# Experts' rows added into two sums in memory by the scatters, and gate and up weights issued ahead of the previous block's down weights

### What is the reference?

```python
def moe_ffn(h, ...):                       # 512 tokens, 64 experts, 8 chosen per token
    scores = sigmoid(t @ w_router)
    _, idx = top_k(masked, 8)              # within the 4 best of 8 groups
    gate = sel / sum(sel) * 2.5
    ...                                    # for each expert, its tokens xb:
    yb = (silu(xb @ we_gate[e]) * (xb @ we_up[e])) @ we_down[e]
    routed = segment_sum(yb * gate, token) # 8 rows per token
    shared = (silu(t @ ws_gate) * (t @ ws_up)) @ ws_down
    return routed + shared

x = x + gt2 * rmsnorm(moe_ffn(h, ...), norm_ffn_post)
```

### What was edited?

In routing, two memory tensors of 512 rows (`sums`) take the place of `expert_rows`. One is cleared; the shared expert's result is written to the other. The third table value (the rank) and its scan go. The scatter of an even block adds to the first sum, that of an odd block to the second, by token number. SyncE loads gate and up of block b, then down of block b-1, and later `x1`, into a buffer of its own, before the last blocks. The closing stage reads the two sums, adds them on VectorE, and finishes a tile after the next tile's additions.

```diff
 # routing, SyncE
+            sp.wait_ge(s_zero, 1)
+            for t in range(NT):
+                for half in range(2):
+                    sp.dma_start(moe.sums[1][t * P:(t + 1) * P, half * N:half * N + N], nothing).then_inc(s_clear, 16)
             for b in range(moe.RING):
                 moe.load_gate_up(sp, b, b)
-                moe.load_down(sp, b, b)
+                if b < moe.RING - 1:
+                    moe.load_down(sp, b, b)
+            for t in range(NT):
+                sp.wait_ge(s_dnA, 2 * t + 2)
+                sp.dma_start(moe.sums[0][t * P:(t + 1) * P, :], shared[:, t, :]).then_inc(moe.s_base, 16)
+            sp.wait_ge(s_clear, 16 * 2 * NT)
 # routing, VectorE
-            link(V.tensor_tensor_scan(rank..., resets..., sel..., 0.0, ALU.mult, ALU.add))
-            link(V.tensor_tensor(rank[:, :, :], rank[:, :, :], sel[:, :, :], ALU.subtract))
-            for t in range(NT):
-                link.sign(V.tensor_scalar(values[:, t * NE:(t + 1) * NE, 2], rank[:, t, :], tokf[:, 2, t:t + 1], None, ALU.add))
 # expert loop, SyncE
-            with sp.Fori(1, NE // RING) as turn:
-                for u in range(RING):
-                    sp.wait_ge(s_gu, RING * turn + (u - RING + 1))
-                    moe.load_gate_up(sp, RING * turn + u, u)
-                    sp.wait_ge(s_y, RING * turn + (u - RING + 1))
-                    moe.load_down(sp, RING * turn + u, u)
+            def weights(b, u):
+                sp.wait_ge(s_gu, b + (1 - RING))
+                moe.load_gate_up(sp, b, u)
+                if not (isinstance(b, int) and b == RING):
+                    sp.wait_ge(s_y, b - RING)
+                moe.load_down(sp, b - 1, (u - 1) % RING)
+            for u in range(RING):
+                weights(RING + u, u)
+            with sp.Fori(2, NE // RING) as turn:
+                for u in range(RING):
+                    weights(RING * turn + u, u)
+            sp.wait_ge(s_y, NE - RING)
+            moe.load_down(sp, NE - 1, (NE - 1) % RING)
+            sp.wait_ge(moe.s_base, 16 * NT)
+            sp.dma_start(moe.x1[:, :, :], keep.x1_dram...).then_inc(moe.s_x1, 16)
...
-            sp.wait_ge(s_y, count)
-            sp.dma_start(moe.x1[:, :, :], keep.x1_dram...).then_inc(s_x1, 16)
-            sp.wait_ge(s_x1, 16)
 # expert loop, GpSimd
-                pool.indirect_dma_start(moe.rows, bass.IndirectOffsetOnAxis(row_ids[:, u % 4, 0:1], 0), y[:, u % 2, :], None,
-                                        bounds_check=last_row, oob_is_err=False).then_inc(s_out[u % 2], 16)
+                pool.indirect_dma_start(moe.sums[u % 2], bass.IndirectOffsetOnAxis(targets[:, u % 4, 0:1], 0), y[:, u % 2, :], None,
+                                        bounds_check=last_token, oob_is_err=False, compute_op=ALU.add).then_inc(s_out[u % 2], 16)
 # closing stage, SyncE
-            for t in range(LAST):
-                sp.dma_start(rows[:, t, 0:H, :], expert_rows[t][:, 0:H, :]).then_inc(s_pe_in[t], 16)
-                sp.dma_start(rows[:, t, H:TOPK, :], expert_rows[t][:, H:TOPK, :]).then_inc(s_dve_in[t], 16)
...
+            for t in range(NT):
+                for i in range(2):
+                    sp.dma_start(halves[:, i, t, :], moe.sums[i][t * P:(t + 1) * P, :]).then_inc(s_in[t], 16)
 # closing stage, TensorE: all of it goes (it added shared and four rows)
 # closing stage, VectorE
-                V.tensor_tensor(y[:, t, cols(half)], rows[:, t, H, cols(half)], bank[2 * t + half][:, :], ALU.add).then_inc(s_y, 1)
+                V.tensor_tensor(y[:, t, cols(half)], halves[:, 0, t, cols(half)], halves[:, 1, t, cols(half)], ALU.add).then_inc(s_y, 1)
...
+            for t in range(NT):
+                dve.wait_ge(s_in[t], 32)
                 for half in range(2):
                     add(t, half)
                 for half in range(2):
                     gated(t, half)
-                finish(t)
+                if t:
+                    finish(t - 1)
+            finish(NT - 1)
```

More of the change, by code:

```diff
@@ L1535 @@
 MAXB = NE + S * TOPK // P - 1
-NO_TOKEN, NO_ROW = 8 * S, 16 * S * TOPK
+NO_TOKEN = 8 * S
 BIG = 1e30
@@ L1569, in route @@
         wsd, wr, g8 = old(2, D), old(KD, NE), old(NT, NG, 8)
-        scores, biased, sel, gated, left, rank, resets = (old(NT, NE) for _ in range(7))
+        scores, biased, sel, gated, left = (old(NT, NE) for _ in range(5))
         gs, top4, top8 = (m.sb(n, [P, NT, 8]) for n in ("gs", "top4", "top8"))
@@ L1573, in route @@
         gmask = m.sb("gmask", [P, NT, NG])
+        shared, nothing = moe.x1, old(N)
         total, over = m.sb("total", [P, NT]), m.sb("over", [P, NT])
-        toki, tokf, pi, pf = m.sb("toki", [P, NT], I32), m.sb("tokf", [P, 3, NT]), m.sb("pi", [P, 1], I32), m.sb("pf", [P, 1])
+        toki, tokf, pi, pf = m.sb("toki", [P, NT], I32), m.sb("tokf", [P, 2, NT]), m.sb("pi", [P, 1], I32), m.sb("pf", [P, 1])
         iota_i = m.sb("iota_i", [P, S], I32)
-        values = m.sb("table_values", [P, NT * NE, 3])
+        values = m.sb("table_values", [P, NT * NE, 2])
         colf, before = m.sb("colf4", [P, P]), m.sb("before", [P, P])
@@ L1583, in route @@
         s_h, s_wr, s_ws = [m.sem(f"p4_h2_{t}_in") for t in range(NT)], m.sem("p4_router_in"), m.sem("p4_shared_in")
-        s_io = m.sem("p4_iotas")
+        s_io, s_zero, s_clear = m.sem("p4_iotas"), m.sem("p4_nothing"), m.sem("p4_sums_cleared")
         s_t, s_tA, s_tV = m.sem("p4_h2_turned"), m.sem("p4_h2T_by_scalar"), m.sem("p4_h2T_by_vector")
@@ L1612, in _ @@
             pool.iota(iota_i[:, :], [[1, S]], base=0, channel_multiplier=0).then_inc(s_io, 1)
[L1613 to L1617, removed]
+            pool.memset(moe.offsets[:, :], float(NO_TOKEN)).then_inc(s_io, 1)
+            pool.memset(nothing, 0.0).then_inc(s_zero, 1)
         @block.scalar
@@ L1645, in _ @@
                 for half in range(2):
-                    act.activation(moe.shared[:, t, half * N:half * N + N], bank[6 + half][:, :], ACT.Copy).then_inc(s_dnA, 1)
+                    act.activation(shared[:, t, half * N:half * N + N], bank[6 + half][:, :], ACT.Copy).then_inc(s_dnA, 1)
         @block.tensor
@@ L1731, in hidden @@
                 V.tensor_tensor(gu[:, t % 2, :], sig[:, t % 2, :], bank[4 + t % 2][:, DE:2 * DE], ALU.mult).then_inc(s_sV, 1)
-            dve.wait_ge(s_io, 7)
+            dve.wait_ge(s_io, 4)
             link.sign(V.tensor_copy(tokf[:, 0, :], toki[:, :]))
@@ L1739, in _ @@
             link.sign(V.tensor_scalar(tokf[:, 1, :], tokf[:, 0, :], float(-NO_TOKEN), None, ALU.add))
-            link.sign(V.tensor_scalar(tokf[:, 2, :], tokf[:, 0, :], float(TOPK), float(-NO_ROW), ALU.mult, ALU.add))
             for t in range(NT):
@@ L1786, in _ @@
                 link.sign(V.tensor_scalar(values[:, t * NE:(t + 1) * NE, 1], sel[:, t, :], 0.0, tokf[:, 1, t:t + 1], ALU.mult, ALU.add))
-            link(V.tensor_tensor_scan(rank[:, :, :].rearrange("p t e -> p (t e)"), resets[:, :, :].rearrange("p t e -> p (t e)"),
-                                      sel[:, :, :].rearrange("p t e -> p (t e)"), 0.0, ALU.mult, ALU.add))
-            link(V.tensor_tensor(rank[:, :, :], rank[:, :, :], sel[:, :, :], ALU.subtract))
-            for t in range(NT):
-                link.sign(V.tensor_scalar(values[:, t * NE:(t + 1) * NE, 2], rank[:, t, :], tokf[:, 2, t:t + 1], None, ALU.add))
             link.wait()
@@ L1838, in plan_experts @@
         raw = Memory(nc, first_use)
[L1839 to L1842, removed]
+        gate_up = [raw.sb(f"gate_up{i}", [P, 2, KD, DE]) for i in range(moe.RING)]
+    low = [m.sb(f"gate_up_low{i}", [P, 2, KD, DE], F32R) for i in range(moe.RING)]
+    moe.gate_up, moe.low = gate_up, low
     moe.down = m.sb("down_ring", [P, moe.RING, 2, D])
     moe.place = m.sb("place", [P, NT, NE])
-    moe.parts = m.sb("table_parts", [P, NT, NE, 3, 3], BF16)
+    moe.parts = m.sb("table_parts", [P, NT, NE, 2, 3], BF16)
     moe.iota = m.sb("iota", [P, S])
@@ L1849, in plan_experts @@
     moe.n_blocks = m.sb("n_blocks", [1, 1], I32)
-    moe.offsets = m.sb("offsets", [P, 2])
+    moe.offsets = m.sb("no_token", [P, 1])
     moe.s_gate_up = [m.sem(f"expert_gate_up{i}_in") for i in range(moe.RING)]
     moe.s_down = [m.sem(f"expert_down{i}_in") for i in range(moe.RING)]
-    moe.rows = nc.dram_tensor("expert_rows", (S * TOPK, D), F32, kind="Internal").ap()
+    moe.sums = [nc.dram_tensor(f"expert_sums{i}", (S, D), F32, kind="Internal").ap() for i in range(2)]
     halves = [w["we_gate"][0].rearrange("e (p k) n -> e p k n", k=KD), w["we_up"][0].rearrange("e (p k) n -> e p k n", k=KD)]
@@ L1879, in experts @@
         hot = m.sb("hot", [P, 2, NT, P], BF16)
-        column = m.sb("column", [P, 2, NT, 9], BF16)
-        number = m.sb("number", [P, 4, 3])
+        column = m.sb("column", [P, 2, NT, 6], BF16)
+        number = m.sb("number", [P, 4, 2])
         tokens = m.sb("tokens", [P, 4, 1], U32)
-        row_ids = m.sb("row_ids", [P, 4, 1], U32)
+        targets = m.sb("targets", [P, 4, 1], U32)
```

(73 more changed lines are left out.)

### What does the profiler show before the change?

How to read it: one execution, slowest core, us unless ns; L and a number is a source line. 1 busy time by engine, 2 the same in 40 slices (tenths; PEclk the granted TensorE clock), 3 DMA queues, 4 the chain that set the end, 5 groups by cost and what they waited for, 6 DMA issues and landing times. The chain is left out here.

```text
span 1508.0 us, 18807 instructions
## 1 busy us (share of the span) xinstructions
PE 1352.0 (90%) x5795; PEld 926.9 (61%) x5795; DVE 1045.0 (69%) x1646; ACT 613.3 (41%) x928; POOL 344.7 (23%) x350
## 2 busy tenths in 40 slices
PE   6799999965589799869699999999999999999947
PEld 3577676723589544344476777777777777776713
DVE  4539999959833252325688887887888888888617
ACT  3322222142123211211465565665665665655502
POOL 0344324133000000000223232232232333232200
PEclk9799999876699899979799999999999999999969
DMA  8343534110000440094289999989999988999358
GB/s 305 144 148 131 202 133 146 49 70 0 1 1 1 168 167 14 28 355 196 78 330 346 364 352 347 359 349 347 365 384 368 356 343 348 361 351 338 143 212 352
DMA packets 85841, 341.34 MB, mean 226 GB/s; under 512 B 16983, under 2 KB 20241, under 8 KB 58661
## 3 DMA queue, kind: packets, MB, share of 16 engines
q1 hardware_dynamic: 65976, 307.07, 53.2%
q0 software_dynamic: 19584, 33.60, 6.2%
q10 hardware_dynamic: 236, 0.09, 0.0%
HBM read 334.40 MB, written 44.04 MB: 251 GB/s over the span
## 5 line engine op out<-in xcount | busy, mean ns | idle before, releaser
L2144 DVE TENSOR_TENSOR gate_up_low<-gate_up,gate_up_high 128x1024 fp32r<-128x1024 f32 x204 | 245.3, 1223 | 47.2 <-ACT gate_up_high L2035 41.9
L2116 PE MATMUL py<-down_ring,hT 128*128 128x512 f32 x544 | 250.0, 602 | 0.9 <-ACT hT L2054 0.9
L2077 PE MATMUL p_gate_up<-gate_up_high,x_hi 128*128 128x512 f32 x544 | 242.7, 446 | 5.3 <-DVE x_lo L2153 5.3
L2077 PE MATMUL p_gate_up<-gate_up_low,x_hi 128*128 128x512 f32 x544 | 216.6, 398 | 0.0
L2077 PE MATMUL p_gate_up<-gate_up_high,x_lo 128*128 128x512 f32 x544 | 216.6, 398 | 0.0
L2035 ACT ACTIVATE gate_up_high<-gate_up 128x1024 fp32r<-128x1024 f32 x204 | 204.1, 1052 | 1.0 <-issue 0.8
L2116 PEld LDWEIGHTS py<-down_ring,hT 128*128 128x128 f32 x544 | 97.9, 190 | 98.8 <-issue 98.7
L2006 POOL TENSOR_TENSOR carrier<-offsets 1x1 f32<-1x1 f32 x136 | 28.7, 211 | 535.9 <-DVE tokens L2162 487.3
L269 POOL TENSOR_TENSOR ring_lo<-ring,w_hi 128x2048 fp32r<-128x2048 f32 x19 | 91.6, 4823 | 179.0 <-ACT w_hi L310 179.0
L2077 PEld LDWEIGHTS p_gate_up<-gate_up_high,x_hi 128*128 128x128 f32 x544 | 104.0, 191 | 45.6 <-issue 21.2
L429 PE MATMUL pz<-h_hi,w_hi 128*128 128x512 f32 x304 | 123.4, 406 | 7.7 <-DVE h_lo L497 7.7
(11 more groups left out here) (363 smaller groups left out, 2034.8 us busy)
## 6 DMA issues: line engine op xcount, KB each, us to landing
down_ring<-in_we_down SPq DMA_DIRECT2D x68, 1024.0 KB, 8.7
gate_up<-in_we_gate SPq DMA_DIRECT2D x51, 1024.0 KB
gate_up<-in_we_up SPq DMA_DIRECT2D x51, 1024.0 KB
ring<-in_w_ada SPq DMA_DIRECT2D x12, 2048.0 KB, 8.1
ring<-in_w_in SPq DMA_DIRECT2D x9, 2048.0 KB, 10.4
x_again<-in_we_gate SPq DMA_DIRECT2D x17, 1024.0 KB
x_again<-in_we_up SPq DMA_DIRECT2D x17, 1024.0 KB
rows<-expert_rows SPq DMA_DIRECT2D x6, 2048.0 KB, 18.4
```

The costliest lines, as they stand in the source:

```text
L2077: mm = pe.matmul(pgu[u % 2][:, :], x[:, u % 2, k, :], weights, start=(k == 0 and n == 0), stop=(k == KD - 1 and n == 2))
L2116: mm = pe.matmul(py[half][:, :], hT[:, u % 2, k, :], weights[:, k, half * N:half * N + N], start=(k == 0), stop=(k == 1))
L2144: V.tensor_tensor(moe.low[u % RING][:, :, piece(i), :], moe.gate_up[u % RING][:, :, piece(i), :], exact(w_hi[:, u % 2, :, piece(i), :]), A ...
```

### What were the times without the change?

| what | value |
|---|---|
| median of 3 runs | 1518.84 us |
| profiled execution, its own time | 1509.81 us |
| its span, first to last instruction | 1508.0 us |
| mean granted TensorE clock | 0.938 |
| busy, share of span: TensorE, VectorE, ScalarE, GpSimd | 90%, 69%, 41%, 23% |
| packets of the hardware queue, share of 16 engines | 53.2% (307.07 MB) |
| packets of the software queue, share of 16 engines | 6.2% (33.60 MB) |
| read from and written to memory | 334.40 MB, 44.04 MB |

### Did it help?

The edit cost 1.2% of the run time.

| what | before | after |
|---|---|---|
| median time of 10 runs each | 1516.32 us | 1529.63 us (1522.39 to 1541.12) |
| ratio, 95% interval | | 1.0115 [1.0086, 1.0145] |
| profiled execution, its own time | 1509.81 us | 1527.99 us |
| its span | 1508.0 us | 1526.2 us |
| software queue, share of 16 engines | 6.2% (33.60 MB) | 9.1% (33.62 MB) |

The change made the kernel about 1.2% slower (0.9 to 1.5% by the interval). The span splits at the copy of each block's result to `y` by VectorE, which stands once per block. The lines of this copy, before (first fence) and after (second): count, shortest, median and longest in ns, first and last start in us.

The account below looks back on a forecast made before the run. TensorE was taken to bound the expert loop and, after the change, VectorE the closing stage. Savings of 27, about 3 and about 2 us made 32 us, with adding scatters at no cost: forecast 1488 us, range 1472 to 1532.

Parts of the forecast that it names:

- the room for adding in the loop: Expert loop: reading old rows adds 25 GB/s to 355, below the 413 reached, so adding scatters cost no time.
- The rival: Expert loop: added rows occupying DMA three times as long stretch it by 41 us, to 1528 us; slower by over 1%: 0.16.
- The order of loads at 0 us: Expert loop: issuing gate and up ahead of down buys slack that nothing spends, 0 us.
- The closing stage: Closing stage: fewer reads, VectorE setting the pace, 25.5 us in place of 52.5, 27 us less.
- x1 out of the gap: Gap ahead of the closing stage: the load of x1 leaves it, about 3 us less.
- Routing's 2 us: Routing: it loses some short vector instructions, about 2 us less.
- the 32 us: Whole kernel: total saving forecast from closing stage (27 us), x1's load (about 3) and routing (about 2).

### Why was the prediction wrong?

The main cause of the measured outcome: adding a block's rows into memory occupies the DMA engines about twice as long as storing them, and the expert loop had no room for it. By packet time (how long a queue's packets occupy the 16 engines) gather and scatter together took 2.13 us a block in place of 1.39 with plain scatters, and a plain store is about 0.67 of that 1.39. The loop became 48.2 us longer (685.8 to 734.0), more than the 26.4 us that the end won. With the scatters made plain, so that no sum is formed, and all else kept, the kernel took 1477.16 us, 2.3% below the kernel before; with adding kept and half of the down weights left out, 1480.18 us.

- **The step that failed: the room for adding in the loop.** The prediction said that reading the old rows would add 25 GB/s to 355, below the 413 GB/s reached in the closing stage, and so it put the cost of adding at nothing. Both sides of that comparison were wrong. The cost is packet time, which the byte columns do not show: software-queue bytes stayed at 0.52 MB a block while its time rose by half. And 413 GB/s was reached by reads of whole rows (and one store) with the engines at 1.00. The loop before asked for 355 GB/s and already held them at 0.92; the loop after, which did wait for DMA, moved 335 GB/s by count at 0.94, or some 359 with the old rows counted in (an estimate: 55 x 0.26 MB more in 600 us). The Trainium skill (HBM Reference, Specifications (TRN2)) puts a lone streaming core at about 425 GB/s. The closing stage's 413 GB/s comes near that, and the loop does not. The sum in engine time, from rows at hand, would have warned: the loop stood at 0.92, the scatter's half of 13.8% comes again, 0.99 in all, and no kernel here held more than 0.95 over 780 to 1380 us.
- **The rival was named with too high a threshold.** It asked for an added row at three times a stored one to reach 1528 us. At twice, by packet time (0.73 us more, against 0.67 for a second plain store), the kernel took 1529.63 us. TensorE needs 10.2 us a block where weights are on time (682.4 us over 67 steps), DMA had 8.16 + 2.13 = 10.3 us of work per block, and a block took 10.9 us: the engines stopped short of a share of 1.00, at 0.94, and why they did is not shown. That 1528 lies so near to the measured time is luck: the rival's loop was 41 us longer at three times, the measured one 48.2 at twice. The Trainium skill (DMA: Bandwidth & Descriptors, Rules for kernel authors) says that an accumulating DMA reads its destination and writes it later. The doubled packet time is in keeping with that.
- **The order of loads at 0 us: wrong once DMA set the pace.** Issuing gate and up ahead of down was put at nothing from a loop that waited for no weights. With adding scatters the old order took 1550.9 us, 21 us more than the new one: loads issued earlier kept the engines at 0.94 in place of 0.90.
- **The closing stage was right.** 27 us less was forecast from its first load to the end, and it is 28.7 (52.4 to 23.7), with VectorE setting the pace at 3.7 us per tile, where 4.2 was forecast. One reading on the way was too long: of the 30.9 us that VectorE was said to idle for rows, 14.7 lie between the last block's copy and the old stage's first load, 12.2 ahead of the first tile's additions and 4.0 ahead of two later tiles.
- **x1 out of the gap: not won.** Loading `x1` before the last blocks was to shorten the gap from the last copy to the closing stage's first load by 3 us. The gap was 15.4 us and is 17.7. On GpSimd after, the last scatter waits for the one before:

```profile
1481.53 1.56 POOL L2030 DMA_INDIRECT expert_sums<-y,targets  x1 [0.46 <-issue]
1488.73 0.18 POOL L2012 TENSOR_TENSOR carrier<-no_token 1x1 f32<-1x1 f32 x1 [5.64 <-DMA expert_sums<-y,targets]
1489.37 1.56 POOL L2030 DMA_INDIRECT expert_sums<-y,targets  x1 [0.46 <-issue]
```

  An adding scatter takes 7.2 us from issue to the release of the next step here, although the weights are all in. With plain scatters the last one waited for none, and the same gap was 11.4 us, 4 us less than before: the term was right without adding. Of the 6.3 us between 17.7 and 11.4, 3.0 lie ahead of the last scatter's issue and 3.3 behind it.
- **Routing's 2 us: not won either.** Fewer short vector instructions were to save them. The first gate and up product starts at 729.1 us and started at 729.7. The tables are ready 4 us earlier, but VectorE then waits longer for the shared expert's sigmoid:

```profile
707.12 0.42 DVE L1735 TENSOR_TENSOR sig<-sig,d 128x256 f32<-128x256 f32 x1 [8.69 <-ACT sig L1640]
```

  That wait was 5.65 us before. The first block's copy came 3.6 us earlier in this profile; other kernels with the changed routing have it at 750.9 to 759.2 us, so that is no gain of the change.
- **Two sums were loose.** 1518.84 less the 32 us is 1486.8 and not 1488, and the loop's gate and up products ran over 701.7 us and not 705. Neither bears on the miss.

### What carries over to other kernels?

Judge the room for more DMA work by packet time in the stage where it runs, whatever GB/s another stage reaches. Add up the packet time of one step, an added row counted twice, and hold it against the time that the compute engine needs for the step: here 9.6 us with plain scatters (94.1% of 600 us over 59 blocks) against TensorE's 10.2 us ran without a wait for weights, and 10.3 us with adding did not fit. Leave a margin, as no loop here kept the engines above 0.95 over 600 us, and packet time changes with what runs beside it. Adding in memory moves the cost of a sum from a closing stage, where it is paid once, into every scatter, so it pays only where the loop has DMA time to spare. A reordering of loads that looks idle in a loop bound by TensorE has a price or a worth as soon as transfers set the pace.

### What was not expected of the hardware?

The read and write counts of the page are the same with adding and with plain scatters (321.82 and 48.23 MB), and so are the software queue's 19584 packets. If the old rows are read back for adding, they are in neither count; only the time per packet shows them. The loop could be held back by DMA at a mean engine share of 0.94, and at 0.90 with the loads issued later, while with plain scatters it ran at 0.94 (356 GB/s) without one wait for weights: the share alone does not tell whether transfers are late; the time from issue to landing (27.5 us against 9.6) and the waits do.
